# An expert stage rebuilt as one pipeline, with half of the expert weights copied to bf16 scratch during earlier stages

### What does this kernel compute?

```python
def expert_choice_moe(xn, w_router, w_gate, w_up, w_down):
    cap = EC_CAPACITY * N // N_EXPERTS                      # 2 * 4096 // 16 = 512
    aff = jax.nn.softmax(jnp.einsum('bnd,de->bne', xn, w_router), axis=-1)
    g, idx = lax.top_k(aff.transpose(0, 2, 1), cap)
    xe = xn[bidx, idx]                                      # (16 experts, 512, 1024)
    hid = jax.nn.silu(xe @ w_gate) * (xe @ w_up)            # each weight 1024 x 2048, float32
    ye = (hid @ w_down) * g[..., None]                      # 2048 x 1024, float32
    return jnp.zeros_like(xn).at[bidx, idx].add(ye)
...
    x = x + g2 * expert_choice_moe(xn2, ...)
return rms_norm(x) * final_norm
```

### What was edited?

It has these parts.

- 96 pieces of the weights of experts 8 to 15 (float32, 2 MB read, 1 MB written each) are copied to bf16 scratch in device memory from GpSimd's queue, six in each of the 8 steps of the recurrence and of the attention. Experts 8 to 15 load from there, in SP's queue; 0 to 7 load as before in GpSimd's.
- The expert outputs are added to a scratch tensor `acc_s` instead of the output. There are four YE buffers, and the four indirect DMAs of an expert wait only for those of the expert before. The down weights have four buffers. The row and turned-row buffers XE and XT are single.
- The rows of expert e+1 are turned between the down matmuls of expert e. The lists of tokens come from 0/1 matrices 128 wide with 20 columns of data instead of 512 wide with 5, for expert 0 ahead of the stage and for e+1 during expert e.
- The search takes 13 rounds in which three thresholds are tried, two counted on VectorE and one on ScalarE. Part of the preparation moves from VectorE to GpSimd.
- The final norm has no stage of its own. During expert 15 all rows are read from `acc_s`, scaled and written, without expert 15's part; the 512 rows of expert 15 are gathered, completed, normed and written over the others last. The inverse root is computed on VectorE by three Newton steps.
- Some semaphores are shared under common names.

```diff
+    acc_d = nc.dram_tensor("acc_s", [NLAT, D], F32, kind="Internal").ap()
+    wgb_d = nc.dram_tensor("wgb_s", [8, D, DE], BF16, kind="Internal").ap()
+    wub_d = nc.dram_tensor("wub_s", [8, D, DE], BF16, kind="Internal").ap()
+    wdb_d = nc.dram_tensor("wdb_s", [8, DE, D], BF16, kind="Internal").ap()
...
+        def cast_piece(e, c):
+
+            ex, r = divmod(c, 12)
+            m, q = divmod(r, 4)
+            src = (wg_d, wu_d, wd_d)[m][8 + ex].rearrange("a b -> (a b)").rearrange("(q p n) -> q p n", q=4, p=128)
+            dst = (wgb_d, wub_d, wdb_d)[m][ex].rearrange("a b -> (a b)").rearrange("(q p n) -> q p n", q=4, p=128)
+            e.dma_start(out=dst[q], in_=src[q]).then_inc(*dma("cast", "cast", c))
...
+                cast_piece(e, 6 * j)
+                cast_piece(e, 6 * j + 1)
                 e.wait_ge(*at("scan", j, 0))
+                for c in range(4):
+                    cast_piece(e, 6 * j + 2 + c)
...
+                if idx % 3 == 2:
+                    cast_piece(e, 48 + idx // 3)
+            cast_piece(e, 53)
...
+                    if idx % 3 == 1:
+                        cast_piece(e, 48 + 6 * hp + idx // 3)
...
-        WD = [mem.top("WD%d" % i, 8 * 1024, BF16).rearrange("p (f n) -> p f n", f=8) for i in range(3)]
-        idxf = mem.low("idxf", 64)
+        WD = [mem.top("WD%d" % i, 8 * 1024, BF16).rearrange("p (f n) -> p f n", f=8) for i in range(4)]
...
+        ROUNDS = 13
...
+            if ex < 8:
+                e.dma_start(out=WG[n % 2], in_=wg_d[ex].rearrange("(k p) f -> p k f", p=128)[:, :, half * 1024:(half + 1) * 1024]).then_inc(*dma("WG%d" % (n % 2), "WG", n))
+                e.dma_start(out=WU[n % 2], in_=wu_d[ex].rearrange("(k p) f -> p k f", p=128)[:, :, half * 1024:(half + 1) * 1024]).then_inc(*dma("WU%d" % (n % 2), "WU", n))
...
-            if n >= 3:
-                e.wait_ge(*at("d_mm", (n - 3) // 2, 3, 1))
-            e.dma_start(out=WD[n % 3], in_=wd_d[ex].rearrange("(f p) n -> p f n", p=128)[:, half * 8:(half + 1) * 8, :]).then_inc(*dma("WD%d" % (n % 3), "WD", n))
+            if n >= 4:
...
+        def dve_columns(e, ex):
+            if ex >= 2:
+                e.wait_ge(*at("place", (ex - 1) * 32 - 1))
+            e.tensor_tensor(out=RC[ex % 2].rearrange("p (t h c) -> p t h c", t=32, h=4),
+                            in0=HIv[:, :, ex, :].unsqueeze(3).to_broadcast([128, 32, 4, 5]),
+                            in1=colsv[:, :, ex, :].unsqueeze(2).to_broadcast([128, 32, 4, 5]),
+                            op=ALU.mult).then_inc(*up("RC", "RC", ex))
...
-            e.tensor_scalar(out=PM[n % 6], in0=iot, scalar1=codeTv[:, ti, ex:ex + 1], scalar2=None,
+            e.tensor_scalar(out=PM[n % 6], in0=iot, scalar1=LOv[:, ti, ex:ex + 1], scalar2=None,
...
-            e.matmul(banks[0][0:5, :], lhsT=colsv[:, ti, ex, :], rhs=PM[n % 6], start=(ti == 0),
+                e.wait_ge(*at("RC", ex))
+                pe_take(e, 1, ("PL", ex))
+            e.matmul(banks[1][:, 0:20], lhsT=PM[n % 6], rhs=RC[ex % 2][:, ti * 20:(ti + 1) * 20], start=(ti == 0),
...
-            for it in range(25):
-                e.wait_ge(*at("count", it))
+            for it in range(ROUNDS):
+                e.wait_ge(*at("count", it, 1))
+                e.wait_ge(*at("signs", it))
                 pe_take(e, 1, ("above", it))
-                e.matmul(banks[1][:, 0:2], lhsT=Gm, rhs=cnt8, start=True, stop=True).then_inc(*up("pe_search", "total", it))
-            e.wait_ge(*at("count", 25))
-            e.wait_ge(*whole("consts6"))
+                e.matmul(banks[1][:, 0:3], lhsT=Gm, rhs=cnt8, start=True, stop=True).then_inc(*up("pe_search", "total", it))
...
-            for ex in range(PRE):
...
+            for it in range(ROUNDS):
+                e.wait_ge(*at("mid", it))
+                e.activation(out=JS, in_=A8, func=AF.Sign, bias=mid8[:, 2:3], scale=-1.0,
+                             accum_out=cnt8[:, 2:3]).then_inc(*up("signs", "signs", it))
...
+                e.tensor_scalar(out=mid8, in0=k3[:, 0:3], scalar1=wk, scalar2=lo8, op0=ALU.mult,
+                                op1=ALU.add).then_inc(*up("dve_search", "mid", it))
                 e.wait_ge(*at("mid", it))
-                e.tensor_scalar(out=CM8, in0=A8, scalar1=mid8, scalar2=0.0, op0=ALU.is_ge, op1=ALU.add,
-                                accum_out=cnt8[:, 0:1]).then_inc(*up("dve_search", "count", it))
+                for k in range(2):
+                    e.tensor_scalar(out=CN8 if k else CM8, in0=A8, scalar1=mid8[:, k:k + 1], scalar2=0.0, op0=ALU.is_ge, op1=ALU.add,
+                                    accum_out=cnt8[:, k:k + 1]).then_inc(*up("dve_search", "count", it, k))
...
+            for ti in range(6):
+                dve_place(e, 0, ti)
+            e.wait_ge(*at("cols"))
+            e.wait_ge(*at("HI", 3))
+            dve_columns(e, 0)
+            for ti in range(6, 32):
+                dve_place(e, 0, ti)
+            dve_columns(e, 1)
+            dve_places(e, 0)
...
+            for ex in range(8, NE):
+                load_d(e, ex, 0)
+                load_d(e, ex, 1)
+                load_g(e, ex, 0)
+                load_g(e, ex, 1)
+            for s_ in range(4):
+                e.wait_ge(*at("added", LAST - 1, s_))
+            e.wait_ge(*at("d_mm", LAST - 1, 3, 1))
+            for ti in range(12):
+                load(ti)
+            for g in range(8):
+                for ti in range(4 * g, 4 * g + 4):
+                    e.wait_ge(*at("yo", ti))
+                    e.dma_start(out=out_d[ti * 128:(ti + 1) * 128, :], in_=xo[ti % 12]).then_inc(*dma("store%d" % (ti % 12), "outf", ti))
+                for ti in range(4 * g, 4 * g + 4):
+                    if ti + 12 < 32:
+                        load(ti + 12)
...
+                if ex >= 1:
+                    e.wait_ge(*at("x_tr", ex - 1, 7))
...
+            load_d(e, 1, 0)
             for ex in range(NE):
                 if ex + 1 < NE:
+                    if 1 <= ex < 7:
+                        load_d(e, ex + 1, 0)
+                    if ex < 7:
...
+                        load_g(e, ex + 1, 1)
+                    for s_ in range(4):
+                        e.wait_ge(*at("YE", ex, s_, 1))
+                        if s_ == 0 and ex >= 1:
+                            for q in range(4):
+                                e.wait_ge(*at("added", ex - 1, q))
+                        e.indirect_dma_start(out=acc_d[:, :], out_offset=bass.IndirectOffsetOnAxis(ap=idxiv[:, ex, s_:s_ + 1], axis=0),
+                                             in_=YE[s_], in_offset=None, compute_op=ALU.add).then_inc(*dma("added%d" % s_, "added", ex, s_))
+                else:
+                    for q in range(4):
+                        e.wait_ge(*at("added", ex - 1, q))
+                    e.wait_ge(*at("u_mm", ex * 16 + 7))
+                    for s_ in range(4):
+                        e.indirect_dma_start(out=XO[:, s_, :], out_offset=None, in_=acc_d[:, :],
+                                             in_offset=bass.IndirectOffsetOnAxis(ap=idxiv[:, ex, s_:s_ + 1], axis=0)).then_inc(*dma("XO", "XO", s_))
+                    for t_ in range(20, 32):
+                        e.wait_ge(*at("outf", t_))
+                    for s_ in range(4):
+                        e.wait_ge(*at("last", s_))
+                        e.indirect_dma_start(out=out_d[:, :], out_offset=bass.IndirectOffsetOnAxis(ap=idxiv[:, ex, s_:s_ + 1], axis=0),
+                                             in_=YE[s_], in_offset=None).then_inc(*dma("added%d" % s_, "fixed", s_))
+                    for s_ in range(4):
+                        e.wait_ge(*at("fixed", s_))
...
+                    for ex_, ti in place_of(ex, f):
+                        pe_place(e, ex_, ti)
...
+                for g in range(8):
+                    s_, hf = g // 2, g % 2
+                    pe_take(e, 6 + hf, ("YE", ex, s_, hf))
+                    for f in range(16):
+                        if g == 0 and f >= 12:
+                            e.wait_ge(*at("HT", ex * 16 + f))
+                        elif g == 0 and f == 0:
+                            e.wait_ge(*at("HT", ex * 16 + 11))
+                        m = e.matmul(banks[6 + hf], lhsT=HTv[:, f, s_ * 128:(s_ + 1) * 128],
+                                     rhs=WD[(ex * 2 + f // 8) % 4][:, f % 8, hf * 512:(hf + 1) * 512],
+                                     start=(f == 0), stop=(f == 15))
+                    m.then_inc(*up("d_mm", "d_mm", ex, s_, hf))
+                    if ex + 1 < NE and 2 <= g < 6:
+                        turned(ex + 1, 2 * (g - 2))
+                        turned(ex + 1, 2 * (g - 2) + 1)
...
+                    if ex == LAST:
+                        for ti in squares_at(f):
+                            square(ti)
...
+            def weighted(ex, s_, hf):
+                if hf == 0 and ex >= 1:
+                    e.wait_ge(*at("added", ex - 1, s_))
```

(125 more changed lines are left out.)

358 lines of the change are left out of this document (163 added, 195 removed).

### What does the profiler show before the change?

How to read it: one execution, slowest core, us unless ns; L and a number is a source line. 1 busy time by engine, 2 the same in 40 slices (tenths; PEclk the granted TensorE clock), 3 DMA queues, 4 the chain that set the end, 5 groups by cost and what they waited for, 6 DMA issues and landing times.

```text
span 4827.1 us, 58389 instructions; the slowest of 8 cores (4794.5 to 4827.1 us)
## 1 busy us (share of the span) xinstructions
PE 3537.1 (73%) x18652; PEld 1626.2 (34%) x18652; DVE 1889.3 (39%) x3295; ACT 1674.8 (35%) x2527; POOL 802.1 (17%) x673
## 2 busy tenths in 40 slices
PE   4555445339887787597778755999998999999980
PEld 2212111114444444243434332333333333333440
DVE  4356566624777676001333334222222222222213
ACT  5476767711677678232121210111111111111103
POOL 0011111011223221001232320111111111111111
PEclk8767666669899898798888866999999999999995
DMA  9300001042322222655242334788788888888858
GB/s 212 71 15 15 15 15 29 9 107 94 75 71 66 66 73 61 123 95 178 90 157 80 122 79 88 133 150 145 135 149 149 137 141 150 148 146 151 145 89 291
DMA packets 338352, 513.95 MB, mean 106 GB/s; under 512 B 142222, under 2 KB 189968, under 8 KB 333456
## 3 DMA queue, kind: packets, MB, share of 16 engines
q0 software_dynamic: 198160, 328.23, 38.5%
q1 hardware_dynamic: 139906, 181.99, 12.1%
HBM read 621.59 MB, written 124.52 MB: 155 GB/s over the span
## 4 chain that ended last, share of the span: by engine, by line
PE 53%; DMA 12%; DVE 11%; ACT 11%; issue 7%; POOL 3%; DVEq 0%; POOLq 0%; ACTq 0%; SPq 0%
PE psum L1603 10%; PE psum L1609 9%; DMA out<-YE,idxi 6%; PE psum L1624 5%; PE psum L1115 5%; PE psum L1240 4%; PE psum L829 3%; PE psum L1405 3%; PE psum L846 2%; DVE EB L1045 2%; PE psum L475 2%; PE psum L467 2%; PE psum L1228 2%; DVE I L610 1%; ACT I L523 1%
## 5 line engine op out<-in xcount | busy, mean ns | idle before, releaser
L1624 PE MATMUL psum<-WD,HT 128*128 128x512 bf16 x2048 | 480.9, 399 | 92.3 <-DVE YE L1677 89.7
L1603 PE MATMUL psum<-XT,WG 128*128 128x512 bf16 x2048 | 501.6, 389 | 14.9 <-DVE XT L1658 14.9
L1609 PE MATMUL psum<-XT,WU 128*128 128x512 bf16 x2048 | 485.0, 380 | 0.0
L1668 DVE TENSOR_TENSOR HT<-psum,SGx 128x512 bf16<-128x512 f32 x256 | 177.1, 692 | 754.9 <-PE psum L1609 749.3
L1645 ACT ACTIVATE SGx<-psum 128x512 f32<-128x512 f32 x256 | 152.9, 597 | 875.0 <-PE psum L1603 857.6
L829 PE MATMUL psum<-xnT,wq 128*128 128x512 bf16 (+1 forms) x1088 | 298.8, 403 | 103.6 <-DMA wq<-w_in 103.6
L484 PE MATMUL psum<-XCB,wg 128*128 128x512 bf16 (+1 forms) x288 | 142.2, 537 | 308.7 <-ACT XCB L542 147.6
L961 ACT ACTIVATE EB<-psum 128x1024 bf16<-128x1024 f32 (+4 forms) x384 | 309.7, 826 | 93.4 <-PE psum L869 52.9
L1624 PEld LDWEIGHTS psum<-WD,HT 128*128 128x128 bf16 x2048 | 206.1, 102 | 360.5 <-issue 145.5
L1603 PEld LDWEIGHTS psum<-XT,WG 128*128 128x128 bf16 x2048 | 185.2, 99 | 306.6 <-issue 125.1
L1609 PEld LDWEIGHTS psum<-XT,WU 128*128 128x128 bf16 x2048 | 201.3, 98 | 244.9 <-issue 5.9
(11 more groups left out here) (183 smaller groups left out, 5438.1 us busy)
## 6 DMA issues: line engine op xcount, KB each, us to landing
WG<-w_exp_gate POOLq DMA_DIRECT2D x32, 2048.0 KB, 14.7
WU<-w_exp_up POOLq DMA_DIRECT2D x32, 2048.0 KB, 24.5
WD<-w_exp_down POOLq DMA_DIRECT2D x32, 2048.0 KB, 28.3
VK<-V_s SPq DMA_DIRECT2D x64, 432.0 KB, 4.4
xin<-x SPq DMA_DIRECT2D x32, 512.0 KB, 8.1
sg_s<-SGB SPq DMA_DIRECT2D x16, 1024.0 KB, 6.1
xt<-x SPq DMA_DIRECT2D x32, 512.0 KB, 4.9
out<-x POOLq DMA_DIRECT2D x32, 512.0 KB, 6.1
```

The source lines that it names most:

```text
L1603: m = e.matmul(banks[2 + u % 2], lhsT=WG[n % 2][:, k, f % 8 * 128:(f % 8 + 1) * 128], rhs=XT[ex % 2][:, k, :], start=(k == 0), stop=(k == 7))
L1609: m = e.matmul(banks[4 + u % 2], lhsT=WU[n % 2][:, k, f % 8 * 128:(f % 8 + 1) * 128], rhs=XT[ex % 2][:, k, :], start=(k == 0), stop=(k == 7))
L1624: m = e.matmul(banks[6 + hf], lhsT=HTv[:, f, s_ * 128:(s_ + 1) * 128], rhs=WD[(ex * 2 + f // 8) % 3][:, f % 8, hf * 512:(hf + 1) * 512], s ...
L1668: e.tensor_tensor(out=HTv[:, f, :], in0=banks[4 + u % 2], in1=SGx[u % 2], op=ALU.mult).then_inc(*up("HT", "HT", u))
```

### What were the times without the change?

| what | value |
|---|---|
| median of 3 runs | 4831.31 us |
| profiled execution, span of its slowest core | 4827.1 us |
| PE busy in the span | 3537.1 us (73%) |
| DMA rate over the span | mean 106 GB/s |
| granted TensorE clock, mean of the eight cores | 0.849 to 0.853 |

### Did it help?

The kernel now needs 7.5% less time.

The changed kernel took 4490.89 us, the median of 5 runs, against 4831.31 us; the ratio of their times is 0.9248, 95% interval 0.9158 to 0.9338. It is faster by some 7.5%.

The account below looks back on a forecast made before the run. The expert stage was taken as bound by a chain that leaves TensorE only at the seams. 4831 less 257 (experts), 35 (routing) and 95 (end), plus 25 (attention), gave 4469 us; predicted 4470, 8 in 10 between 4395 and 4590.

Parts of the forecast that it names:

- The forecast said 257: Expert stage: sixteen experts take 1480 us instead of about 1737, 257 less.
- three removals: Expert stage: lists shrink to about 2 us, four YE buffers remove the wait, turning between matmuls costs about 3 us.
- 8.5, the 16 pairs of matmuls: Each expert before the change: 16 pairs of list matmuls at 0.53 us take 8.5 us.
- 90 us for experts 8 to 15 and 95 for 0 to 7: Expert stage: time of one expert after the change, 90 us in the later eight, 95 in the first eight.
- the 384 matmuls' 83 us: Each expert: 384 matmuls of its weights at the high clock, 0.216 us each, need 83 us.
- bound by the DMA, as forecast: Experts 0 to 7: the DMA comes near, its share 0.84 before, 92 of 109 us; hence 95 us each.
- 17 us on the chain less 8 that were hidden: Each expert before: wait for the indirect add about 17 us, some 8 hidden behind matmuls still to run.
- 25 were forecast: Attention: GpSimd's issues and longer latency of loads, with the copies added, may cost 25 us.
- the 7 us that were forecast: Recurrence and attention: each of the 96 copies costs some 7 us of a DMA mostly idle or 0.3 busy.
- The way to a slower kernel in the forecast: Recurrence and attention: six 26 us copies hold the queue 156 us per 115 us step, giving about 5125 us; slower: 0.03.
- not 35: Routing and first gather, 120 us before: 13 longer rounds for 25 and one list ahead instead of two save about 35.
- not 95: End of the kernel: final norm's 109 us and last adds' 32 shrink to a tail of about 45, saving 95.

### Why was the prediction right in its sum and where its steps missed?

The forecast was 4470 us with a range of 4395 to 4590; measured were 4490.89 us. The direction, the place and the size are right. The terms:

**The main cause: an expert costs TensorE less.** The expert stage went from 1718.9 to 1416.7 us, 302 of the 350 us by which the profiled executions differ. The forecast said 257, from three removals: the wait for the indirect add, the wide lists of tokens, and the pause in which rows are turned. The first and the last are shown by runs, the lists are read from the chains. With four output buffers and unchained adds alone, the old kernel's expert went from 109.5 to 101.3 us and the kernel from 4830.7 to 4712.1. With the turning put back behind the down groups alone, an expert that does not wait for weights took 90.6 us instead of 85.5. What is left, 101.3 less 85.5 less 5.1, is 10.7 us. It is the lists: in the old kernel with four buffers, the one expert of the chain that made no lists took 91.05 us, 10.2 less than the others, and in the changed kernel lists take 0.7 us. The forecast had put them at 8.5, the 16 pairs of matmuls; the chain of the kernel before has 2 us more at their end, where the finished list is copied and goes through one more small matmul. No run undid the lists.

**The sizes within it were too cautious.** Forecast were 90 us for experts 8 to 15 and 95 for 0 to 7, 1480 us for the stage; measured were 85.5 for experts 7 to 14, 91.5 in the mean of 0 to 6 and 92.9 for expert 15, 1416.7 in all. The step that missed is the 384 matmuls' 83 us plus 2 for lists, 3 for turning, and 2 of margin: the measured additions are 0.7 and 1.8 us and no margin, because without a seam TensorE stays at a granted clock of 1.00, its 2.4 GHz level, for 598 us on end, where the old kernel's had 0.96. The stage of before was mis-sized too, the other way: 1737 us were set, 16 times 109.2 would be 1747, and it took 1718.9. So the 257 us forecast for the stage are the difference of two terms that were 18 and 63 us too large.

**The first experts are bound by the DMA, as forecast, and the copies take that bound away from the others.** The DMA's busy share was 1.00 in experts 0 to 7 and 0.62 in 8 to 14. Without the copies, with float32 loads for all, experts 8 to 14 took 94.0 us each and the kernel 4529.9: the copies are worth some 50 us net (53 by the kernels' times, 47 by the stages: 75 of the experts less 28 of the attention). They are not the main cause, as that kernel is still some 300 us faster than the one before. Nor is the second queue: with the bf16 weights loaded in GpSimd's queue, the kernel took 4479.2 us and the experts the same 85.5. The Trainium skill says, in DMA: Bandwidth & Descriptors, under Issuing engines are not separate DMA queues, that transfers issued from different engines run on the same 16 DMA engines, so that a second issuer adds no bandwidth; this run agrees, with a DMA that is 0.66 busy and so has room.

**An add's wait depends on what is ahead of it in the queue.** The forecast took 17 us on the chain less 8 that were hidden, so 9; the four buffers took 8.2 us off the old kernel's expert. With the adds chained again and two buffers, experts 0 to 6 took 102.8 us in the mean instead of 91.5, and the later ones stayed at 85.5 us; the kernel took 4560.8 us. The first add landed after 27.15 us with float32 loads ahead of it, and adds in 7.3 us without. So in these runs the buffers matter only where float32 weights stand ahead of the adds in the queue.

**The price in the attention was 37 us where 25 were forecast,** and the recurrence paid nothing (its end is at 1044.6 us for 1044.2). The forecast named GpSimd's issues and longer latency of loads in general. With all copies left out the attention took 943 us in the median of the cores, for 971: the copies cost 28 us, close to the forecast, and the other 9 us over the 934 of before stand without them and stay open. 25 of the 28 had one cause: in each step, query and key weights that TensorE soon waits for are issued right behind a copy in GpSimd's queue, and landed in 10.9 us in the median instead of 5.6. With them ahead of that copy the attention took 946 us instead of 971 and the kernel 4461.85, a single time. The same page of the Trainium skill, under Two DMAs through the same engine are not ordered, says that descriptors in one queue of one DMA engine start in order; these waits, 49.4 us with the copy ahead and 22.3 us with it behind, agree.

**A copy cost the DMA about the 7 us that were forecast, and took longer to land.** From 250 to 1044 us, in the recurrence, the columns of the stretches are these, in the kernel before and below it in the changed one:

```profile
250.00:1044.00 794.00, 351.84 (x1215) 124.27 (x1214) 450.29 (x113) 530.13 (x508) 100.79 (x53) 0.65 0.13 25
```

```profile
250.00:1044.00 794.00, 351.48 (x1215) 124.11 (x1215) 450.46 (x113) 530.32 (x509) 134.21 (x99) 0.65 0.63 86
```

The DMA's share rises from 0.13 to 0.63 with 46 copies, and in the attention from 0.33 to 0.63 with 48: 8.6 and 6.4 us of 16 busy engines a copy, an estimate from these shares. The medians of landing on the page, 13.2, 12.8 and 12.0 us by weight, mix two cases: 9.3 to 9.7 us in the attention, where copies are issued one at a time, and 19.5 to 27.3 us in this part of the recurrence, where four issued together land up to 38.5 us after their issue. The way to a slower kernel in the forecast took 26 us a copy, one after the other, 156 us for six in a step of 115. No row gave the 26 us, and it did not open: in seven of the eight steps of the recurrence all six had landed 78 to 80 us after the first was issued, the steps came about 98 us apart, and the weights of the next step, issued just ahead of the copies, landed in 5.3 to 7.7 us there (4.1 to 5.6 before).

**Routing saved 25 us, not 35.** The forecast priced the new rounds too low. The first and last matmul of the search were 60.3 us apart before (25 rounds, 24 intervals of 2.5 us) and 51.4 us after (13 rounds, 12 intervals of 4.3); halving their number saved 9 us. The other 16 lie behind the search, where only one list is made ahead and part of the preparation is off VectorE.

**The end saved 60 us, not 95.** The forecast set 141 us (the final norm's 109 and 32 of the last adds) against a tail of 45. Both numbers missed. From the last down matmul to the end it was 120.2 us, as part of the 32 us ran beside the last groups; and the new tail is 60.0. Its chain is VectorE's work, not transfers alone:

```profile
4433.57 1.28 DVE xo L1877
...
4443.57 6.06 DVE xo L1877 x5
...
4458.11 3.24 DMA out<-xo
...
4463.51 0.98 POOL out L1728
...
4466.04 0.95 POOL out L1728
```

VectorE scales tiles of 1024 columns at 1.28 us each and runs the small steps of the inverse roots until 4458 us; only then come the last store and, behind it, the four indirect writes of the completed rows. Some of the norm's price stands ahead of the last down matmul too: expert 15 took 92.9 us for matmuls that need 83, and TensorE waited 6.8 us in it for VectorE to empty psum (YE), behind tiles of the norm (xo, 1.28 us, ahead of YE, 0.67, at 4385 us in the chain).

The misses cancel: the experts gave 45 us more, routing and the end 45 less together, the attention cost 12 more. That the sum came this close is luck in that part; the mechanism of the expert stage, 302 of the 350 us, is what the forecast had right.

### What carries over to other kernels?

Count what a seam between two work items costs on the chain before the work itself: here a wait for a late add, a pause for turning and lists that used 5 of 128 rows were a quarter of each expert. Once the seams are gone, the weight stream is the next bound: ask what the DMA's busy share will be at the new, shorter period. Work given to an idle queue is cheap if nothing urgent is issued behind it: issue the urgent load first, then the copy.

### What did the runs show of the hardware?

- A weight load that turns float32 to bf16 costs the DMA much more than one of bf16: with the first the DMA was busy at 1.00 over periods of 91.5 us, with the second at 0.62 over 85.5 us, though both write the same 12 MB to the core's memory. That is about 92 against 53 us of 16 busy engines an expert, gathers and adds included, by share times period. The float32 load reads twice the bytes and converts; the two were not separated.
- A pause of TensorE was absorbed while the DMA was full: with rows turned after the down matmuls, a pause of 5 us at each seam, the first eight experts took 728.1 us together in the median of the cores, for 727.4 without it (736.8 for 726.1 on the slowest core). Making the adds wait moved the sum of the first seven by 79 us, as the DMA then idles too (0.92 for 1.00).
- With no gap on TensorE, eight 512-column matmuls took 1.73 us each time for 598 us at a granted clock of 1.00. After the 5 us pause at a seam of the kernel before, the first eight took 3.2 to 3.5 us at 9 of 15 seams and 1.7 to 1.9 us at the other six.
- The time to landing is not what a transfer costs: copies of 2 MB of float32 landed in 9.3 to 9.7 us one at a time and in up to 38.5 us when four were issued together, for some 6 to 9 us of 16 busy engines each.
